# The first phase's weights as plain fp32 pieces with a cast on Pool, and a new order of the first microseconds

## The diff under test

SyncE loads the weights as 13 fp32 pieces into four staging buffers, and Pool casts each into its bf16 home, counted by one semaphore; a piece waits until the piece before it in the same buffer has been cast. Two of the buffers lie inside W3G, so W3G's own five pieces use the other two. These two lie on the tiles `px` and `ps`, so ScalarE's work on gates and scores waits for all 13 casts. x tile 1 is asked for right after the two pieces of `wa`, without a wait; the tables are stored and loaded from the planned order; x tile 2 no longer waits for `wq`. The sines of block 0 follow the first tile's squares and normalisation, the second indicator tile (`ind`) follows the first normalised tile, and the `eb` matmuls follow the first projections. A one-column Ln is put ahead of the first two `rs`. The planner's assumed times change accordingly.

```diff
-LANDED = {"x0": 14.0, "wa": 22.0, "tab0": 21.0, "x1": 32.0, "w2": 36.0, "w3q": 44.0, "wq": 50.0, "posi0": 5.0, "ipack": 7.0, "w3g": 84.0, "wkv": 90.0}
+LANDED = {"x0": 12.5, "w0": 15.5, "w1": 18.0, "x1": 24.0, "w2": 27.0, "w3": 30.0, "posi0": 5.0, "ipack": 7.0}
+PIECES = [("wa", 0, 1792, 0), ("wa", 1792, 3584, 1), ("w2", 0, 2048, 2), ("w3q", 0, 2048, 3), ("w3q", 2048, 3072, 0), ("w3q", 3072, 4096, 1), ("wq", 0, 2048, 2),
+          ("w3g", 0, 1664, 0), ("w3g", 1664, 3328, 1), ("w3g", 3328, 4992, 0), ("w3g", 4992, 6592, 1), ("w3g", 6592, 8192, 0), ("wkv", 0, 1024, 1)]
+AHEAD = 4
+NP = len(PIECES)
+EARLY = {("P", "eb"): 0.35, ("V", "ebr"): 0.5, ("V", "h"): 0.7, ("V", "kvn"): 0.7, ("A", "rs"): 1.3, ("A", "sq"): 0.98}
...
+def stage_before(k):
+
+    same = [i for i in range(k) if PIECES[i][3] == PIECES[k][3]]
+    return same[-1] if same else None
 
...
     add("V", ("rope", 0), 0, [D("posi0")])
-    add("A", ("sins", 0), 1, [("V", ("rope", 0))])
+    for k, (name, lo, hi, _) in enumerate(PIECES):
+        if k >= AHEAD:
+            add("S", ("w", k), 10 + 2.4 * k, [("G", ("cast", stage_before(k))), ("S", ("w", k - 1)) if k > AHEAD else None])
+        add("G", ("cast", k), 5 + 2.4 * k, [("S", ("w", k)) if k >= AHEAD else D("w%d" % k), ("G", ("cast", k - 1)) if k else None])
+        tasks[("G", ("cast", k))] = (0.1 + (hi - lo) * 0.00125,) + tasks[("G", ("cast", k))][1:]
+    add("S", ("tabs0",), 22, [("A", ("sins", 0))])
+    add("S", ("tabl0",), 30, [("S", ("tabs0",))])
+    add("A", ("sins", 0), 9, [("V", ("rope", 0)), ("A", ("rs", 0))])
     for b in range(1, NB):
-        add("V", ("rope", b), 48 + 6 * b, [("S", ("posi",)), ("V", ("rope", b - 1))])
-    late = ("S", ("late",)) if NB > 1 else D("tab0")
+        add("V", ("rope", b), 46 + 10 * b, [("S", ("posi",)), ("V", ("rope", b - 1))])
+    late = ("S", ("late",)) if NB > 1 else ("S", ("tabl0",))
     if NB > 1:
-        add("S", ("posi",), 30, [D("x1")])
+        add("S", ("posi",), 41, [("S", ("w", 6))] + [D("x1")])
         add("S", ("late",), 74, [("A", ("late",))])
         add("A", ("late",), 72, [("V", ("rope", b)) for b in range(1, NB)] + [("A", ("rs", 0))])
     for t in range(2):
-        add("V", ("ind", t), 2 + t, [D("ipack"), ("V", ("rope", 0))])
+        add("V", ("ind", t), 2 + 18 * t, [D("ipack"), ("V", ("rope", 0)), ("V", ("h", 0, 7)) if t else None])
     for k in range(14):
-        add("P", ("eb", k), 3 + 0.5 * k, [("V", ("ind", k // 7))])
-        add("V", ("ebr", k), 4 + 0.5 * k, [("P", ("eb", k))])
+        add("P", ("eb", k), 38 + 0.8 * k, [("V", ("ind", k // 7)), ("P", ("vs", 0))])
+        add("V", ("ebr", k), 38 + 0.8 * k, [("P", ("eb", k))])
         frees[("eb", k)] = ("V", ("ebr", k))
     for t in range(2):
-        add("A", ("eb", t), 20 + t, [("V", ("ebr", 7 * t + 6)), ("A", ("rs", 0))])
-    add("G", ("ebm",), 30, [("A", ("eb", 1))])
+        add("A", ("eb", t), 48 + 8 * t, [("V", ("ebr", 7 * t + 6)), ("A", ("rs", 0))])
+    add("G", ("ebm",), 62, [("A", ("eb", 1))])
...
-                add("S", ("x", n), 40 if n == 2 else at(w) - 14, [("V", ("h", n - 2, 7)), D("wq") if n == 2 else None])
+                add("S", ("x", n), 40 if n == 2 else at(w) - 14, [("V", ("h", n - 2, 7))])
             for k in range(4):
                 add("A", ("sq", n, k), at(w + 0.03 * k), [x, ("P", ("ss", n - 1)) if n else None, ("A", ("sq", n, k - 1)) if k else None,
-                                                          ("A", ("sins", 0))])
+                                                          ("A", ("sins", 0)) if n else None])
...
-            add("A", g, at(f) + 2, [("P", g), ("V", ("sg",) + gate_no(c - 2)[1:]) if c >= 2 else None, ("A", gate_no(c - 1)) if c else None])
+            add("A", g, at(f) + 2, [("P", g), cast("wkv"), ("V", ("sg",) + gate_no(c - 2)[1:]) if c >= 2 else None, ("A", gate_no(c - 1)) if c else None])
...
+        STAGE = [SB("stage%d" % i, [128, 1920], F32, tmp_off + 7680 * i) for i in range(2)]
+        STAGE += [SB("stage%d" % (2 + i), [128, 2048], F32, w3g_off + 8192 * i) for i in range(2)]
...
+        def weight_source(i):
+
+            name, lo, hi, st = PIECES[i]
+            return {"wa": wa_in, "w2": w2_in, "w3q": w3q_in, "wq": wq_in, "w3g": w3g_in, "wkv": wkv_in}[name][:, lo:hi]
+
+        def stage_view(i):
+
+            name, lo, hi, st = PIECES[i]
+            return STAGE[st][:, 0:hi - lo]
+
+        def weight_home(i):
+
+            name, lo, hi, st = PIECES[i]
+            if name == "wkv":
+                return WKV[:, lo:hi]
+            return {"wa": WA, "w2": W2, "w3q": W3Q, "wq": WQ, "w3g": W3G}[name][:].rearrange("p k c -> p (k c)")[:, lo:hi]
+
+        def wait_weight(q, name, col):
+
+            q.wait_ge(s_cast, cast_piece(name, col) + 1)
+
...
-            store_table(0)
-            load_tabx(0)
-            load_tabo(0)
-            q.wait_ge(s_wa, 16)
+            def load_piece(i):
+
+
+                if i >= AHEAD:
+                    q.wait_ge(s_cast, stage_before(i) + 1)
+                e.dma_start(out=stage_view(i), in_=weight_source(i)).then_inc(s_stage[PIECES[i][3]], 16)
+
+            load_piece(0)
+            load_piece(1)
             e.dma_start(out=XT[1][:].rearrange("p k t -> p (k t)"), in_=xt_in[1]).then_inc(s_x[1], 16)
+            load_piece(2)
+            load_piece(3)
             for en in order["S"]:
                 k = en[0]
                 if k == "x":
                     n = en[1]
                     q.wait_ge(s_h, hidx[("h", n - 2, 7)] + 1)
-                    if n == 2:
-                        q.wait_ge(s_wq, 16)
                     e.dma_start(out=XT[n % 2][:].rearrange("p k t -> p (k t)"), in_=xt_in[n]).then_inc(s_x[n % 2], 16)
+                elif k == "w":
+                    load_piece(en[1])
+                elif k == "tabs0":
+                    store_table(0)
+                elif k == "tabl0":
+                    load_tabx(0)
+                    load_tabo(0)
...
-            def proj(en, n, W, lo, H):
+            def proj(en, n, W, name, lo, H):
 
                 for kc in range(NKC):
+                    wait_weight(q, name, (kc + 1) * W.shape[2])
...
                     n = en[1]
+                    if n < 2:
+                        e.activation(out=PRIMED, in_=ONEC[:, 0:1], func=AF.Ln)
...
+                    q.wait_ge(s_cast, NP)
                     T = GT[c % 2]
                     e.activation(out=T[:], in_=bank_of(*en), func=AF.Exp, scale=-1.0).then_inc(s_gact, 1)
...
-            q.wait_ge(s_x0[1], 16)
-            e.dma_start(out=WA[:].rearrange("p k c -> p (k c)"), in_=wa_in).then_inc(s_wa, 16)
-            q.wait_ge(s_x[1], 16)
-            e.dma_start(out=W2[:].rearrange("p k c -> p (k c)"), in_=w2_in).then_inc(s_w2, 16)
-            e.dma_start(out=W3Q[:].rearrange("p k c -> p (k c)"), in_=w3q_in).then_inc(s_w3q, 16)
-            e.dma_start(out=WQ[:].rearrange("p k c -> p (k c)"), in_=wq_in).then_inc(s_wq, 16)
-
             e.iota(TI[:], pattern=[[1, 128]], base=0, channel_multiplier=-1).then_inc(s_const, 1)
...
             q.wait_ge(s_const, 15)
-            q.wait_ge(s_ind, 2)
-            for t in range(2):
-                q.wait_ge(s_ebx, t + 1)
-                e.tensor_tensor(out=EB[:, t, :, :], in0=EB[:, t, :, :], in1=TM[t][:].unsqueeze(1).to_broadcast([128, 8, 128]), op=ALU.mult).then_inc(s_ebm, 1)
-            q.wait_ge(s_ebm, 2)
-            q.wait_ge(s_x[0], 16)
-            e.dma_start(out=W3G[:].rearrange("p k c -> p (k c)"), in_=w3g_in).then_inc(s_w3g, 16)
-            e.dma_start(out=WKV[:], in_=wkv_in).then_inc(s_wkv, 16)
             for en in order["G"]:
-                if en[0] == "vp1":
+                if en[0] == "cast":
+                    i = en[1]
+                    q.wait_ge(s_stage[PIECES[i][3]], 16 * (stage_turn(i) + 1))
+                    if PIECES[i][0] == "w3g":
+                        q.wait_ge(s_cast, i)
+                    e.tensor_copy(out=weight_home(i), in_=stage_view(i)).then_inc(s_cast, 1)
+                elif en[0] == "ebm":
+                    q.wait_ge(s_ind, 2)
+                    for t in range(2):
+                        q.wait_ge(s_ebx, t + 1)
+                        e.tensor_tensor(out=EB[:, t, :, :], in0=EB[:, t, :, :], in1=TM[t][:].unsqueeze(1).to_broadcast([128, 8, 128]), op=ALU.mult).then_inc(s_ebm, 1)
+                elif en[0] == "vp1":
 
```

More of the change, by code:

```diff
@@ L62, with cast_piece, stage_turn @@
 }
-WAY = {"x": 10.5, "q": 6.0, "late": 6.0, "tabx": 4.0, "tabo": 5.0, "kr": 4.0, "g": 7.0, "posi": 8.0, "qr": 10.0}
+WORK.update({("S", "w"): 0.4, ("S", "tabs0"): 0.9, ("S", "tabl0"): 1.8})
+WAY = {"w": 0.0, "tabs0": 7.0, "tabl0": 7.0, "x": 10.5, "q": 6.0, "late": 6.0, "tabx": 4.0, "tabo": 5.0, "kr": 4.0, "g": 7.0, "posi": 8.0, "qr": 10.0}
 GROUPS = ("b", "ss", "kv", "kr", "ks", "vs", "kvss", "ql", "qss", "qs", "qh", "gate", "sc", "pv", "eb")
```

(63 more changed lines are left out.)

11 lines of the change are left out of this document (5 added, 6 removed).

## What the kernel has to compute

```python
h = rmsnorm(x, norm_gain[layer])
proj = h @ w_in[layer]
q_lat, kv_lat, k_rope, q_s, k_s, v_s, gate = jnp.split(proj, offs, axis=-1)
o_a = mla_group(q_lat, kv_lat, k_rope, positions, q_a_norm[layer], w_q_b[layer],
                kv_a_norm[layer], w_kv_b[layer])          # 8 heads, causal, rotary part of 32
o_b = swa_group(q_s, k_s, v_s, positions, rel_bias, sinks[layer])   # window 128, bias by distance, sinks
y = jnp.concatenate([o_a, o_b], axis=-1) * jax.nn.silu(gate)
x = x + y @ w_out[layer]
return rmsnorm(x, final_norm)
```

## Where the time went without the edit

| what | value |
|---|---|
| time, median of 3 runs | 1601.95 us |
| the profiled execution, slowest core | span 1603.7 us (cores 1591.8 to 1603.7) |
| PE, ACT, DVE, POOL busy over the span | 1468.5, 1385.9, 884.8, 316.4 us |
| PE busy, 0 to 20, 20 to 40, 40 to 60 us | 3.14, 9.29, 19.16 us; granted clock 1.00, 0.83, 0.91 |
| PE busy, 80 to 100, 100 to 120 us | 15.48, 18.80 us; granted clock 0.91, 1.00 |
| DVE busy, 40 to 60, 80 to 100 us | 14.88, 13.98 us |
| sum of squares of x tile 2 on PE | starts at 66.67 us after 2.91 us idle (released by VectorE), 8 matmuls in 1.89 us |
| first matmul with W3G | 83.11 us |
| Pool copy, 64x512 fp32 | 628 ns |

### Its profile

One profiled execution on the slowest core, in us unless ns is written; L12 is line 12 of the kernel. 1 busy time (PEld: TensorE's weight loads), 2 busy tenths in 40 slices (PEclk: granted clock), 3 DMA queues, 4 the chain that ended last, 5 costly groups with the idle time before them and its releaser, 6 DMA issues.

```text
span 1603.7 us, 56014 instructions; the slowest of 8 cores (1591.8 to 1603.7 us)
## 1 busy us (share of the span) xinstructions
PE 1468.5 (92%) x22931; PEld 738.9 (46%) x22978; DVE 884.8 (55%) x1184; ACT 1385.9 (86%) x1946; POOL 316.4 (20%) x295
## 2 busy tenths in 40 slices
PE   3889999999996899999999999999999999998993
PEld 1334444444432454455555444455544454454541
DVE  6868878877967552213554122464222356566657
ACT  3588888787774899999999999999999988898992
POOL 1224454445565110000110000011000010000000
PEclk9999999999997999999999999999999999999997
DMA  7963345335215311221122222211222031334444
GB/s 184 209 202 100 111 142 155 94 91 157 71 47 124 99 42 48 92 70 62 50 55 65 74 78 62 64 43 42 78 87 78 29 88 32 130 126 155 138 155 158
DMA packets 43961, 155.95 MB, mean 97 GB/s; under 512 B 5568, under 2 KB 7232, under 8 KB 41408
## 3 DMA queue, kind: packets, MB, share of 16 engines
q1 hardware_dynamic: 41696, 144.90, 28.7%
q0 software_dynamic: 2016, 7.47, 3.1%
HBM read 106.86 MB, written 52.95 MB: 100 GB/s over the span
## 4 chain that ended last, share of the span: by engine, by line
PE 74%; DVE 9%; issue 7%; ACT 6%; DMA 2%; POOL 1%; DVEq 0%; SPq 0%; POOLq 0%; ACTq 0%
PE psx L1128 26%; PE psx L974 13%; PE psx L1154 12%; PE psx L1170 6%; PE psx L1107 5%; ACT pt L1302 5%; PE psx L1024 2%; PE psx L1035 2%; DVE rc L1563 1%; PE psx L987 1%; PE psx L1045 1%; PE psx L1004 1%; PE psx L1091 1%; PE psx L1085 1%; DVE ob L1525 1%
## 5 line engine op out<-in xcount | busy, mean ns | idle before, releaser
L1302 ACT ACTIVATE pt<-psx 128x512 bf16<-128x512 f32 (+2 forms) x1306 | 1001.7, 898 | 54.2 <-PE psx L1128 50.3
L1128 PE MATMUL psx<-qr,kt 128*32 128x512 bf16 (+3 forms) x9216 | 744.4, 365 | 17.8 <-ACT pt L1302 9.9
L1128 PEld LDWEIGHTS psx<-qr,kt 128*32 128x32 bf16 x9216 | 300.7, 95 | 345.4 <-issue 239.2
L1154 PE MATMUL psx<-pt,vp 128*32 128x512 bf16 (+3 forms) x4608 | 340.0, 362 | 5.1 <-issue 3.5
L1509 DVE TENSOR_TENSOR rr<-psx,xo 128x512 f32<-128x512 f32 x128 | 88.0, 690 | 371.8 <-PE psx L1107 370.7
L1170 PE MATMUL psx<-pt,vp 128*32 128x512 bf16 (+3 forms) x2304 | 226.8, 363 | 2.1 <-issue 2.1
L1668 POOL TENSOR_TENSOR ps<-px,eb 128x512 bf16<-128x512 f32 x128 | 169.6, 1344 | 178.2 <-ACT px L1271 153.2
L1693 POOL COPY swp<-rc 64x512 f32<-64x512 f32 x31 | 19.5, 628 | 910.2 <-DVE rc L1548 910.2
L1107 PE MATMUL psx<-wo,g 128*32 128x512 bf16 x1792 | 156.2, 383 | 14.3 <-DVE g L1536 6.7
L1154 PEld LDWEIGHTS psx<-pt,vp 128*32 128x32 bf16 x4608 | 137.3, 96 | 65.0 <-issue 9.5
L974 PE MATMUL psx<-ho,w3g 128*128 128x512 bf16 x499 | 119.4, 383 | 5.6 <-DVE qst L1435 3.9
(11 more groups left out here) (140 smaller groups left out, 1599.1 us busy)
## 6 DMA issues: line engine op xcount, KB each, us to landing
xt<-xt SPq DMA_DIRECT2D x15, 2048.0 KB, 10.6
xo<-x_own SPq DMA_DIRECT2D x32, 512.0 KB, 4.3
r_spill<-rr SPq DMA_DIRECT2D x32, 512.0 KB, 3.1
xo<-r_spill SPq DMA_DIRECT2D x32, 512.0 KB, 4.3
out<-ob SPq DMA_DIRECT2D x32, 512.0 KB, 2.9
q_spill<-qst SPq DMA_DIRECT2D x32, 256.0 KB, 4.2
g_spill<-sg SPq DMA_DIRECT2D x16, 512.0 KB, 3.9
qr<-q_spill SPq DMA_DIRECT2D x32, 256.0 KB, 3.5
```

Source lines behind the costliest of these rows:

```text
L1128: m = e.matmul(PSX[rows, o:o + 512 - c0], lhsT=KT[hh][:, k0:k0 + 32], rhs=QR[m_ % 4][:, hh, c0:512], start=True, stop=not (diag and t == 0))
L1154: m = e.matmul(bank(VB)[32 * c:32 * c + 32, c0:512], lhsT=VP[:, kbs[t], 2 * hh, 32 * half:32 * half + 32], rhs=PT[(2 * d + hh) % 5][:, t, ...
L1302: m = e.activation(out=PT[k % 5][:, part, 0:w], in_=src, func=AF.Exp)
```

## A guess before measuring

The prediction took TensorE to be short of data in the first 110 us, behind a chain of transfers. Gains of 16 to 17 us less 5 to 6 us gave net 11 us: 1591 us, range 1583 to 1600.

## Measured

The edit cost 1.1% of the run time.

Against the kernel before, run on the same chip, the changed kernel took 1.0113 times as long, interval 1.0084 to 1.0143. The kernel before had a median of 1603.7 us over four runs; the two runs of the changed kernel that the comparison uses took 1624.17 and 1619.23 us, so it is slower by about 18 us. Two more runs (1656.05 and 1778.6 us), in which cores had a lower granted clock, are left out of this comparison.

A forecast was written before the change was run, and what follows sets the result against it.

The forecast's parts named there:

- At the start TensorE is short of data: First 110 us: a transfer chain (sines stored, tables, x tile 1, W2) leaves TensorE idle 6.32 us before its first projection.
- the second hole: TensorE's 4.04 us idle before the second tile's sum of squares at 40.22 us; about 4 us to be gained.
- The first projection near 24 us: Start-up: weights sent right behind the first tile start it near 24 us instead of 31.05, gaining about 7 us.
- The clock: First projection, 20 to 40 us, ran at granted clock 0.83; 2 us expected to be gained.
- What the start saves reaches the end: TensorE is busy from 120 us on and later phases are untouched, so gains of 16 to 17 us should last.
- The later holes: TensorE's waits of 2.91 us at 66.67 and 3.89 us at 88.89, VectorE being behind; 3 to 4 us gained.
- VectorE takes 5 to 6 us off in all: Total discount on the gains, for bias matmuls (about 3 us), a nearly full VectorE from 60 to 80 us and Pool's casts.
- Pool's casts may slow VectorE further: Casts of about 21,000 columns on Pool, estimated at 26 us, may slow VectorE further; no separate price.
- W3G in place near 60 us: Weight loading: W3G would be in place near 60 us instead of 83.
- The way to the other side: Late fp32 pieces start gates after 90 us while Pool slows VectorE: about 1606 us; chance of slower 0.07.

## Looking back

### Why the prediction was wrong

I forecast 1591 us with 0.64 for faster; the kernel became 1.13% slower, some 30 us away from the forecast and outside the range of 1583 to 1600 us.

**The main cause.** Most of the 18 us come from where the change puts work in the engines' fixed orders, VectorE's above all. The 14 bias groups (small matmuls, their reductions on VectorE, then a product on Pool) went from the start, where TensorE had little to do, to behind the first projections. With these groups alone put back, and everything else as changed, the kernel ran at 1.0047 of the kernel before instead of 1.0113, which is about 10 of the 18 us. Each half of the change loses by itself: the new order alone (sines after the first tile, bias groups and rotary angles later, old weight loads) ran at 1.0063, the new weight path alone at 1.0074. What the weight path loses is only in part explained, as said below.

VectorE's groups from 0 to 110 us, first of the kernel before the change, then after it (xcount, busy us, mean ns, idle before):

```profile
L1356 DVE SCALAR_TENSOR_TENSOR hx<-xt,cpack,rs 128x512 bf16<-128x512 f32 x16 | 12.7, 850 | 7.4 <-ACT rs L1224 7.4
L1356 DVE SCALAR_TENSOR_TENSOR ho<-xt,cpack,rs 128x512 bf16<-128x512 f32 x16 | 10.8, 748 | 0.3 <-ACT rs L1224 0.3
...
L1375 DVE TENSOR_REDUCE eb<-psx 128x160 f32<-128x480 f32 (+1 forms) x14 | 7.5, 611 | 0.0
```

```profile
L1431 DVE SCALAR_TENSOR_TENSOR hx<-xt,cpack,rs 128x512 bf16<-128x512 f32 x16 | 17.4, 1127 | 2.1 <-ACT rs L1297 2.1
L1431 DVE SCALAR_TENSOR_TENSOR ho<-xt,cpack,rs 128x512 bf16<-128x512 f32 x16 | 15.0, 973 | 7.6 <-ACT rs L1297 7.5
...
L1450 DVE TENSOR_REDUCE eb<-psx 128x160 f32<-128x480 f32 (+1 forms) x14 | 7.8, 606 | 0.0
```

The same 32 normalisations take 32.4 us instead of 23.5, 8.9 us more, and in 110 us VectorE finishes 106 instructions in 82.08 us where it finished 117 in 81.35.

Point by point:

- *At the start TensorE is short of data: a chain of transfers makes the hole before the first projection.* Misread. Before the change that projection, at 31.05 us, was released by VectorE: `wa` was asked for at 11.91 us and took 10.6 us to land, but the first tile's normalisation ran from 24.64 to 30.03. With the new weight path and the old order it began at 30.11 us, with the old weight loads and the new order at 20.84. Only the second hole, before the squares of the second tile at 40.22 us, was one of transfers.
- *The first projection near 24 us.* It came, and by more than forecast: near 22 us (before 31.05), x tile 1 was there by 25.49 us (forecast 28), and its squares were summed from 29.63 us (before 40.22). By the two runs just named the first of these gains belongs to the new order and not to the early weights. The clock gained nothing, where I had put 2 us: 15 matmuls of that projection took 7.45 us after 5.14 before, with the granted clock again at 0.83 from 20 to 40 us and at 0.74 from 40 to 60, where it had been 0.91.
- *What the start saves reaches the end, 16 to 17 us before the losses.* This is the step that failed: the gain of about 9 us at the first projection was gone again by the matmuls of the rotary keys (54.03 us, before 53.56), and x tile 8, which every core asks for once, was asked for at 209.9 us instead of 193.2. TensorE stood idle again for 9.81 us at 37.8 us, because ScalarE's list put the squares of x tile 2 ahead of the second half of the q latent and that tile landed at 44.0 us, 6 us after the planner's 37.9. VectorE stood idle 8.91 us in the same stretch. With the planner told 44.5 us, the changed kernel ran at 1.0071 (1.0056 to 1.0086, against 1.0084 to 1.0143) and asked for x tile 8 some 4 us sooner: the hole is part of the loss, not most of it.
- *The later holes shrink by 3 to 4 us, and VectorE takes 5 to 6 us off in all.* Mis-sized. I had read that VectorE was 18.83 us of 20 busy from 60 to 80 us before the change, and still priced its load as a small discount. The moved bias reductions (14, 7.8 us) fell between 56 and 74 us, in among the normalisations of x tile 2; before, they ran from 20.86 to 34 us around the first tile's normalisation. The bias matmuls took 4.2 us of TensorE where I had put 3. The three rotary blocks, 54 to 66 and 76 to 84 us before, came at 79 to 84 and 94 to 109 us. VectorE was 19.86 of 20 us busy from 60 to 80 us and 18.75 from 80 to 100; TensorE waited for it 2.74 us at 62.00, 2.60 at 93.08, 2.71 at 102.81 and 2.48 at 109.80. ScalarE's sines of the later blocks moved too, from 82.61 to 108.23 us, and TensorE waited 5.69 us for a square that stood behind them. A full VectorE is not the whole of it: with the new order and the old weight loads it was busy 33.58 us of the 40 from 60 to 100, about as before (32.82), and TensorE still waited 6.66 us for bias reductions that stood behind a rotary block and five normalisations.
- *Pool's casts may slow VectorE further.* Named as a doubt, without a price. The casts themselves were cheaper than my 26 us (2,048 columns in 1.89 us, 0.92 ns a column, about 19 us for 20,992; 22.1 us with the collisions), but a VectorE operation with two SBUF inputs that meets one is stretched: a normalisation of 0.74 us took 1.95 us beside a cast, and two took 4.98 us beside the bias product, which the new order had moved there. With every cast made twice in the kernel with the weight path alone, the time rose from 1.0074 to 1.0146.
- *W3G in place near 60 us.* Wrong: the last of its pieces was cast at 84.76 to 86.3 us, since pieces stood behind stores in SyncE's queue (the queue waited 14.0 us for the rotary keys alone). This was not what cost the time: with the pieces put ahead of the stores the casts ended about 10 us sooner, the first gate began 7.3 us sooner, and the kernel still ran at 1.01.
- *The way to the other side.* The picture that I gave for a slower kernel (gates after 90 us and VectorE slowed by Pool, 1606 us) describes what came, the first gate at 93.32 us, but the lateness was the symptom and my time for it was some 16 us too low.

Two operations show the collision directly. Pool's timeline and VectorE's of the changed kernel:

```profile
58.92 1.70 POOL L1721 CAST w3g<-stage 128x1664 bf16<-128x1664 f32 x1 [6.88 <-DMA stage<-w3g]
...
86.25 5.53 POOL L1726 TENSOR_TENSOR eb<-eb,tm 128x1024 f32<-128x1024 f32 x2
91.73 1.50 POOL L1721 CAST wkv<-stage 128x1024 bf16<-128x1024 f32 x1
```

```profile
59.22 1.95 DVE L1431 SCALAR_TENSOR_TENSOR ho<-xt,cpack,rs 128x512 bf16<-128x512 f32 x1
...
87.35 4.98 DVE L1431 SCALAR_TENSOR_TENSOR hx<-xt,cpack,rs 128x512 bf16<-128x512 f32 x2
92.25 1.27 DVE L1510 TENSOR_TENSOR qst<-psx,tabo 128x512 bf16<-128x512 f32 x2
```

The cast ends at 60.62 us, and the normalisation that began at 59.22 ends at 61.17, 0.55 us later, of the 0.74 us that it takes alone. The two `qst` operations at 92.25 us, with one input in PSUM, meet the cast of `wkv` and keep their usual time. The Trainium skill, page "SBUF — State Buffer", section "Who interferes with whom", says that the port pair that VectorE and GpSimd share is an exclusive lock, and that a VectorE instruction with two SBUF inputs contends with a GpSimd instruction that reads SBUF. The trace agrees: operations with two SBUF tiles are stretched (748 to 973 ns in the mean for `ho`), the reductions from PSUM are not (611 and 606 ns).

Two inputs are not a condition for it. In the kernel before, a rotary operation with a single SBUF input took 1.53 us beside a product on Pool, where its like takes 0.43:

```profile
80.97 1.53 DVE L1330 TENSOR_SCALAR sin<-sin 128x512 f32<-128x512 f32 x1
```

```profile
80.95 2.68 POOL L1668 TENSOR_TENSOR ps<-px,eb 128x512 bf16<-128x512 f32 x2 [0.64 <-ACT px L1271]
```

Left open: how the 10 to 12 us of the weight path divide. Taking ScalarE's wait for x tile 2 away moved it from 1.0074 to 1.0053, with overlapping intervals. The rest may come, in parts that no run separates, from the collisions, from the later arrival of single pieces, and from the rotary blocks, whose positions were asked for behind the pieces (at 48.52 us instead of 26.40) and which began at 71.70, 83.08 and 91.33 us instead of 54.00, 61.21 and 75.96. The doubled casts show that collisions can cost this much (11 us), but also delay each piece by one cast; and nearly all of these 11 us were lost before the first projection (40.69 us instead of 30.11), in the first tile's normalisation (15.11 us), which single casts did not meet (5.38 us). A kernel with the casts on an engine that doesn't meet VectorE wasn't tried. The costs don't add up either: with the bias groups back, the planner told of x tile 2 and the pieces ahead of the stores, the changed kernel ran at 1.0054, no better than with the bias groups alone.

### What to carry to other kernels

When a start-up looks short of data, look at what released the first waiting instruction: here it was VectorE, and weights that came early moved the first projection by 0.9 us. Then lay the other engines' work into the time that is won. VectorE was busy 81 to 82 us of the first 110 before and after, so moving its fillers (bias reductions, rotary angles) out of the start put them in front of work for which TensorE was waiting. A cast taken off the transfer and given to Pool is not free because Pool is idle; it is paid by the VectorE operations on SBUF that it meets. A static order built from assumed landing times should be checked against the trace after each change of what shares the transfer engines, since one tile that lands 6 us late stops everything behind it in an in-order engine.

### What the runs showed of the hardware

- The blocking goes both ways and shows as a long instruction, not as idle time. The cast of W2, 2,048 columns, took 3.42 us beside a VectorE comparison of 4.41 us, against 1.89 us alone; with the casts doubled, the first cast of `wa` took 5.71 us against 1.68.
- With more transfers under way at once, each took longer. From 20 to 40 us the transfer engines moved 325 GB/s at a busy share of 0.98 (before 209 at 0.72); x tile 2 (2 MB), asked for at 26.24 us, took 17.7 us, where x tile 1 had taken 10.1 before the change, and a piece of 512 KB asked for right behind it, at 26.66 us, took 18.7 us.
- Two halves of a change, each slower by 0.6 to 0.7%, came to 1.1% together, and undoing single parts gave back 0.1, 0.4 and 0.7%: where engines wait for one another, such parts neither add nor cancel.
